# Moving bonus products, attention-output copy and gate products in the RWKV stage of a decoder step

## The diff under test

In TensorE's queue the bonus products go ahead of the turn of the last attention row; the gates' products go from the head of the next block to behind the first level of tile 0, into banks 6 and 7 in place of banks 4 to 7. In VectorE's queue the copy of the attention outputs goes from behind the bonus to behind the samples' decayed keys. In ScalarE's queue the copies of the gates go behind those of states and rows. The states' transposes take three banks in turn in place of four, the row turns wait for the copy of the attention outputs, and sg and g2 lie at a later address, since they are read later.

```diff
@@ -1006,13 +1006,13 @@
                     lastr = sbuf(st, "last_rows", [(1 + NB) * RT, P])
                     shT = sbuf(st, "shT", [P, RT, NB])
                     tw = sbuf(st, "tw", [64, TOK])
-                    sg = sbuf(st, "sg", [P, TOK])
                     t1 = sbuf(st, "kk", [P, 4, TOK])[:, :, :]
                     shrow = sbuf(st, "shrow", [NB, RPROJ])
                     lora = sbuf(st, "lora", [P, RDIM])
-                    g2 = sbuf(st, "g2", [P, RDIM])
                     t2 = sbuf(st, "kk_squares", [P, 4, TOK])[:, :, :]
                     rx = sbuf(st, "rx", [P, 3, RH, RD])
+                    g2 = sbuf(st, "g2", [P, RDIM])
+                    sg = sbuf(st, "sg", [P, TOK])
                     kF = sbuf(st, "kF", [P, 4, TOK])
                     bF = sbuf(st, "bF", [P, 4, TOK])
                     srow = sbuf(st, "srow", [RD, NB, RDIM])
@@ -1041,7 +1041,7 @@
                         return ps[bank][0:r, :].rearrange("p (h t) -> p h t", h=RH)
                     ROWS = [rowB[:, 0, :], rowB[:, 1, :], rowK[:, 0, :], rowK[:, 1, :], rowB[:, 2, :]]
                     ov_taken = sem("ov_taken")
-                    LOW_BANK, V_BANK, GATES = (0, 1, 2, 3, 4, 5, 0, 1), (4, 5, 7), (0, 1, 3, 2)
+                    LOW_BANK, V_BANK = (0, 1, 2, 3, 4, 5, 0, 1), (4, 5, 7)
 
                     def out_row(s, b):
                         s.wait_ge(weight_ready, b + 1)
@@ -1228,12 +1228,12 @@
                             values(b, 1)
                             new_values(b)
                             both_totals(b)
-                        turn_out(NB - 1)
                         t.wait_ge(bo_ready, 1)
                         t.wait_ge(kk_ready, 1)
                         for c in range(4):
                             mm = t.matmul(ps[c][:, 0:TOK], C("head_ones"), t2[:, c, :], start=True, stop=True)
                         mm.then_inc(bo_full, 1)
+                        turn_out(NB - 1)
                         turn_vs(2)
                         t.wait_ge(ol_ready, NB)
                         for pr_ in range(4):
@@ -1378,8 +1378,6 @@
                             for c in range(4):
                                 last = v.tensor_tensor(bonus[:, c, :], ps[c][:, 0:TOK], vT[:, c, :], ALU.mult)
                             last.then_inc(bonus_ready, 1)
-                            v.wait_ge(ov_full, 1)
-                            v.tensor_copy(mixT[:, 0:4, SEQ:TOK], ps[6][:, 256:512].rearrange("p (g t) -> p g t", g=4)).then_inc(ov_taken, 1)
                             v.wait_ge(ex_out, 2)
                             v.scalar_tensor_tensor(out=AR[:, :, 0, :], in0=kk, scalar=-1.0, in1=t3, op0=ALU.mult, op1=ALU.mult)
                             v.wait_ge(ex_out, 3)
@@ -1392,6 +1390,8 @@
                                     last = v.tensor_tensor(bks[:, n, c, :].rearrange("p (b t) -> p b t", t=DS), src[:, c, SEQ:TOK].rearrange("p (b t) -> p b t", t=DS),
                                                            wends[:, c, :].rearrange("p (b o) -> p b o", o=1).to_broadcast([P, NB, DS]), ALU.mult)
                             last.then_inc(bks_ready, 1)
+                            v.wait_ge(ov_full, 1)
+                            v.tensor_copy(mixT[:, 0:4, SEQ:TOK], ps[6][:, 256:512].rearrange("p (g t) -> p g t", g=4)).then_inc(ov_taken, 1)
 
                             def masked(dst, i, banks, ready):
                                 r = TILES[i][1]
@@ -1459,31 +1459,23 @@
                                     out_cols(s, NB - 1)
                                     s.activation(rowK[64:128, 2, :], ps[7][64:128, :], ACT.Copy)
                                 s.activation(rowV[0:r, i, :], ps[V_BANK[i]][0:r, :], ACT.Copy).then_inc(v_taken, 1)
-                            for n, c in enumerate(GATES):
-                                s.wait_ge(lo_full, 9 + n)
-                                s.activation(gT[:, c, :], ps[4 + c][:, 0:TOK], ACT.Copy).then_inc(lo_act, 1)
                             for q in range(NB):
                                 s.wait_ge(st_full, q + 1)
-                                s.activation(S0T[:, q, :, :], ps[4 + q % 4][:, 0:256].rearrange("p (c v) -> p c v", c=4), ACT.Copy).then_inc(st_free, 1)
+                                s.activation(S0T[:, q, :, :], ps[V_BANK[q % 3]][:, 0:256].rearrange("p (c v) -> p c v", c=4), ACT.Copy).then_inc(st_free, 1)
                             for n in range(5):
                                 s.wait_ge(row_full, n + 1)
                                 s.activation(ROWS[n], ps[6 + n % 2][:, :], ACT.Copy).then_inc(row_act, 1)
+                            for c in range(4):
+                                s.wait_ge(lo_full, 9 + c)
+                                s.activation(gT[:, c, :], ps[6 + c % 2][:, 0:TOK], ACT.Copy).then_inc(lo_act, 1)
 
                         @block.tensor
                         def _(t):
-                            t.wait_ge(tg_ready, 2)
-                            t.wait_ge(g2_in, 16)
-                            for n, c in enumerate(GATES):
-                                t.wait_ge(*(((v_taken, 1), (v_taken, 2), (v_taken, 3), (ov_taken, 1))[n]))
-                                t.matmul(ps[4 + c][:, 0:TOK], g2[:, c * P:(c + 1) * P], sg[:, :], start=True, stop=True).then_inc(lo_full, 1)
                             t.wait_ge(s_in, 16 * NB)
                             for n in range(NB):
-                                if n < 4:
-                                    t.wait_ge(lo_act, (9, 10, 12, 11)[n])
-                                else:
-                                    t.wait_ge(st_free, n - 3)
+                                t.wait_ge(*((v_taken, n + 1) if n < 3 else (st_free, n - 2)))
                                 for c in range(4):
-                                    mm = t.transpose(ps[4 + n % 4][:, c * RD:(c + 1) * RD], srow[:, n, c * P:(c + 1) * P], C("ident", RD, 0, RD))
+                                    mm = t.transpose(ps[V_BANK[n % 3]][:, c * RD:(c + 1) * RD], srow[:, n, c * P:(c + 1) * P], C("ident", RD, 0, RD))
                                 mm.then_inc(st_full, 1)
 
                             def pairs(i, src, banks):
@@ -1509,6 +1501,7 @@
                                 if i == 2:
                                     t.wait_ge(st_free, NB)
                                 pairs(i, bF, (2 * i, 2 * i + 1)).then_inc(pairs_full, 1)
+                            t.wait_ge(ov_taken, 1)
                             for n in range(5):
                                 t.wait_ge(*((k_ready, 4) if n < 4 else (bks_ready, 1)))
                                 if n >= 2:
@@ -1530,8 +1523,14 @@
                                     else:
                                         t.wait_ge(xt_ready, i + 1)
                                     level(i, 2 * i, lambda h, js: BM[js, i, h, 0, :], lambda h, js: X[js, i, h, :]).then_inc(t_full[i], 1)
+                                    if li == 0 and i == 0:
+                                        t.wait_ge(tg_ready, 2)
+                                        t.wait_ge(g2_in, 16)
+                                        for c in range(4):
+                                            t.wait_ge(*((row_act, 5 - c % 2) if c < 2 else (lo_act, 7 + c)))
+                                            t.matmul(ps[6 + c % 2][:, 0:TOK], g2[:, c * P:(c + 1) * P], sg[:, :], start=True, stop=True).then_inc(lo_full, 1)
                                 if li < 3:
-                                    t.wait_ge(*((keys_ready, li) if li else (row_act, 5)))
+                                    t.wait_ge(*((keys_ready, li) if li else (lo_act, 12)))
                                     pairs(li, kF, (6, 7)).then_inc(keys_full, 1)
                                 for i in tiles:
                                     t.wait_ge(t_ready[i], li + 1)
```

## The computation

```python
g = jax.nn.sigmoid(xg) @ p['g2']
kk = (k * p['k_k'])                       # normed per head
k = k * (1 + (a - 1) * p['k_a'])
y, S = rwkv7_scan(r, decay, k, v, -kk, kk * a, S0)
...
yn = yn + jnp.sum(r * k * p['r_k'], axis=-1, keepdims=True) * v      # the bonus
o_b = yn.reshape(B, T, RWKV_DIM) * g                                 # the gates
mix = jnp.concatenate([o_a, o_b], axis=-1) @ p['w_out']              # o_a: attention
```

## Where the time went without the edit

| what | value |
|---|---|
| median of 3 runs | 1768.41 us (1767.06 to 1769.4) |
| profiled execution, its own time | 1771.81 us |
| profiled execution, its span | 1769.8 us |
| mean granted TensorE clock | 0.976 |
| TensorE busy | 1692.3 us (96%) |
| VectorE busy | 640.1 us (36%) |
| ScalarE busy | 331.8 us (19%) |

### One profiled run, no edit

How to read it: one execution, slowest core, us unless ns; L and a number is a source line. 1 busy time by engine, 2 the same in 40 slices (tenths; PEclk the granted TensorE clock), 3 DMA queues, 4 the chain that set the end, 5 groups by cost and what they waited for, 6 DMA issues and landing times.

```text
span 1769.8 us, 43017 instructions
## 1 busy us (share of the span) xinstructions
PE 1692.3 (96%) x19692; PEld 1143.9 (65%) x19692; DVE 640.1 (36%) x1169; ACT 331.8 (19%) x542; POOL 97.9 (6%) x149
## 2 busy tenths in 40 slices
PE   6998998998999999989999999999999999999994
PEld 6966676888999999968435344353443534467373
DVE  4537657648655448556420120100201011010021
ACT  3212235024433334434100000000000000000001
POOL 0017310000000000000000000000000000010100
PEclk9999998999999999999899999999999999999997
DMA  9243631017544435164999999999999999999993
GB/s 278 79 130 107 185 109 19 3 51 217 167 143 144 154 109 160 56 213 134 359 409 417 416 417 417 414 417 415 417 417 407 417 405 413 416 399 417 387 416 133
DMA packets 173689, 477.03 MB, mean 270 GB/s; under 512 B 31290, under 2 KB 115804, under 8 KB 142612
## 3 DMA queue, kind: packets, MB, share of 16 engines
q1 hardware_dynamic: 169038, 459.87, 68.6%
q0 software_dynamic: 4272, 14.36, 2.5%
q10 hardware_dynamic: 198, 0.05, 0.0%
HBM read 461.54 MB, written 15.83 MB: 270 GB/s over the span
## 4 chain that ended last, share of the span: by engine, by line
PE 54%; ACT 1%; DMA 0%; DVE 0%; issue 0%; SPq 0%; POOL 0%; POOLq 0%; ACTq 0%; DVEq 0%
PE bank L2704 49%; PE bank L330 1%; PE bank L332 1%; PE bank L331 1%; PE bank L2555 1%; PE bank L2678 0%; DMA ring<-y_rows_dram,y_index 0%; PE bank L2641 0%; PE bank L2570 0%; PE bank L2634 0%; PE bank L2574 0%; PE bank L2672 0%; PE bank L2562 0%; DVE rowH L3106 0%; DVE rowH L3098 0%
## 5 line engine op out<-in xcount | busy, mean ns | idle before, releaser
L2704 PE MATMUL bank<-ring,x 128*32 128x512 f32 (+1 forms) x6144 | 588.8, 540 | 0.7 <-issue 0.6
L2704 PEld LDWEIGHTS bank<-ring,x 128*32 128x32 f32 x6144 | 227.4, 110 | 330.4 <-issue 318.5
L2704 PE MATMUL bank<-ring,hid 128*32 128x256 f32 x5376 | 292.8, 379 | 0.0
L2704 PEld LDWEIGHTS bank<-ring,hid 128*32 128x32 f32 x5376 | 186.7, 110 | 105.7 <-issue 2.5
L330 PE MATMUL bank<-x_hi,w_hi 128*128 128x320 f32 (+1 forms) x488 | 152.4, 312 | 0.0
L331 PE MATMUL bank<-x_lo,w_hi 128*128 128x320 f32 (+1 forms) x488 | 151.5, 310 | 0.0
L332 PE MATMUL bank<-x_hi,w_lo 128*128 128x320 f32 (+1 forms) x488 | 151.5, 310 | 0.0
L2172 DVE TENSOR_TENSOR w_lo<-ring,w_hi 128x2048 fp32r<-128x2048 f32 (+2 forms) x51 | 112.4, 2208 | 96.8 <-ACT w_hi L2094 96.6
L3057 DVE TENSOR_TENSOR hrow<-sil,bank 128x512 f32<-128x512 f32 (+1 forms) x48 | 26.9, 615 | 300.5 <-PE bank L2704 300.4
L2094 ACT ACTIVATE w_hi<-ring 128x2048 fp32r<-128x2048 f32 (+2 forms) x51 | 94.1, 1847 | 128.3 <-PE bank L332 125.9
L2829 ACT ACTIVATE sil<-bank 128x512 f32<-128x512 f32 (+1 forms) x48 | 22.6, 545 | 453.0 <-PE bank L2704 453.0
(11 more groups left out here) (583 smaller groups left out, 2123.7 us busy)
## 6 DMA issues: line engine op xcount, KB each, us to landing
ring<-in_moe_w_gu SPq DMA_DIRECT2D x128, 1024.0 KB
ring<-in_moe_w_down SPq DMA_DIRECT2D x112, 1024.0 KB
ring<-in_moe_w_gu SPq DMA_DIRECT2D x128, 768.0 KB
ring<-in_ffn_w_gu_even SPq DMA_DIRECT2D x44, 512.0 KB, 4.7
ring<-in_w_in_odd SPq DMA_DIRECT2D x12, 1024.0 KB, 5.5
ring<-in_ffn_w_down_even SPq DMA_DIRECT2D x10, 1024.0 KB, 5.6
proj_ring<-in_w_in_even SPq DMA_DIRECT2D x9, 1024.0 KB, 7.6
pages<-in_cache_mla SPq DMA_DIRECT2D x56, 144.0 KB
```

Source lines behind the costliest of these rows:

```text
L2704: mm = t.matmul(ps[banks[g3]][SL * y:SL * y + SL, 0:w], act[:, g3, k, :], m_ring[:, slot, at + y * w:at + (y + 1) * w], start=start, stop= ...
```

## Measured

New time over old: 0.9964, so close to no change.

The kernel after takes 1762.49 us (median of 13 runs, 1761.18 to 1772.03) against 1768.55 us before (13 runs, 1765.29 to 1778.7): 6.06 us less, ratio 0.9964 with a 95% interval of 0.9949 to 0.9979, which is 3.7 to 9.0 us.

The account below looks back on a forecast made before the run. The prediction took one chain handed between VectorE, ScalarE and TensorE as the bound, with weight DMA nearly idle. Savings of 6.6 + 3 - 0.3, about 9.3 us, gave 1759.0 us, between 1756.0 and 1764.5.

Parts of the forecast that it names:

- The bonus products can run ahead of the last attention row's turn, and VectorE will not wait for them: TensorE, behind the last attention totals: bonus products run at about 283.5 us, ready before VectorE comes at 286.4; wait was 3.54 us.
- All three of VectorE's waits on that chain go, 6.6 us: Before first masking: waits of 3.54 (bonus), 2.22 (attention outputs), 1.12 us (pair products); masking near 293 instead of 299.58.
- The copy of the attention outputs no longer holds the receptance product: VectorE, before the pair products: with the copy moved, the receptance product ends near 291 us instead of 297.07.
- The gates fit into TensorE's gap and the clock will not fall, about 3 us less some tenths: Behind tile 0's first level: 2.42 us of gates fill 2.79 us idle, costing at most tenths; full clock saves 3 us.
- Time taken from the chain reaches the end whole, since the stages behind start when this one ends: Stages behind the chain: they start when it ends, so its whole gain, about 9.3 us, should reach the kernel's end.

## Looking back

### Why the prediction came near, and which step failed

The forecast was 1759.0 us, between 1756.0 and 1764.5; measured are 1762.49, in the range and 3.5 us above the point.

The main cause of the outcome: the stage from the last attention total to the first update of the inverse became 8.51 us shorter (24.13 us in place of 32.64), by a shorter chain (5.80 us) and by a TensorE clock that no longer falls in the first levels (2.71 us). The forecast for this stage was 9.3 us. Of its 8.51 us the kernel shows 6.06, by the interval 3.7 to 9.0, so the times alone leave it open whether the whole of it reached the end.

- *The bonus products can run ahead of the last attention row's turn, and VectorE will not wait for them.* Right. They took 2.40 us and were done before VectorE came to them. Moved alone they shortened the chain to the first masking from 15.14 to 11.38 us.
- *All three of VectorE's waits on that chain go, 6.6 us.* This step failed in part. Two went (3.54 and 2.22 us); the third, for the first pair products, stayed at 1.26 us, because those still follow the attention products and the state turns on TensorE. They were forecast 6.9 us behind the reciprocal of the last attention total (291.3 against 284.44) and began 8.07 us behind it. So 5.80 us: the mechanism was right, this term 0.8 us too high, and that is all that the stage missed.
- *The copy of the attention outputs no longer holds the receptance product.* Right, but of weight only once the gates are out of the way: with the gates in front of the pair products the chain was 11.69 us with the copy moved and 11.38 with it in its old place. With bonus and gates moved, putting it back made the chain 1.26 us longer, 0.86 us of it as the pair products waited for the receptance product, and 0.40 by a lower clock; the kernel did not become slower by it (1761.59 us).
- *The gates fit into TensorE's gap and the clock will not fall, about 3 us less some tenths.* Right, and shown by leaving their products out: TensorE then idled 2.70 us, ran the next levels at the lower clock, and the stretch from first masking to first update grew from 14.79 to 17.35 us with less work in it. With the bonus products and the copy back in their old places and only the gates moved, it was 14.78. Together 2.71 us came of it, as forecast.
- *Time taken from the chain reaches the end whole, since the stages behind start when this one ends.* Open. In the pair of profiles it did not: the same work of the next stage took 19.63 us in place of 16.67. But the profile of before is the odd one: in six other kernels with the change or parts of it, profiled once each, that work took 18.14 to 18.17 us in five and 19.66 in one. What differs is how long the clock is half in it (in windows of 0.2 us): 6.8 us before, 10.2 us in the five, 13.7 us in the changed kernel and the one without gate products. In all eight profiles it falls during the narrow products of the samples' states, and in those two it falls once more, at the stage's start, behind 2.40 us of idle time. Products without use, put at the seam, which cut its idle time to 1.64 us, did not clearly make the kernel faster (1762.17 us). Over the seven kernels with the change or parts of it the stage in front was shorter by 39.5 us in all and the median times by 37.0 (by 8.5 and 6.1 with the change, 3.1 and 3.8 with the gates put back, 6.0 and 3.3 with their products left out). So most of such a gain reached the end, and the 2.96 us of the profile are not shown to be a price of the change.

In windows of half a microsecond over this next stage the granted clock is 0.50 or 1.00 in all eight profiles, but for the windows in which it changes. The Trainium skill, in "TensorE: Matmul & The Clock Gate", section "What's actually happening", names two states of this clock, 1.2 and 2.4 GHz, and says that how many products run at the lower one at a kernel's start differs between runs of one kernel. The two levels agree with these windows; each kernel here was profiled once. Of repeated runs there is the mean clock alone: in 23 runs of the kernel before on one chip it lay between 0.969, in the slowest run (1780.73 us), and 0.979, in the fastest (1766.84 us).

### What to carry to other kernels

In a chain that hands over between engines, look for the product whose inputs are ready while its engine idles, and for work that can move into a gap further on: here the gap paid twice, by the 2.4 us that left the chain and by about 2.6 us of clock that idling cost when the gate products were left out. Look at the edits of one change together, as a move may be worth nothing until another one clears the queue in front. And read more than one profile before a loss in a stage behind is put down to a change: here the same work took 16.67 to 19.66 us in eight profiles, by how long the clock was half.

### What the runs showed of the hardware

TensorE's granted clock fell with the engine shown busy: in all eight profiles it went to half during 128 products of 16 columns, 5.5 to 8.6 us behind the last idle time (1.64 us with the products without use at the seam, 2.40 in the others), with no idle time shown in between. And leaving out 2.68 us of TensorE's work made the stretch around it 2.55 us longer: behind an idle time of 2.70 us the clock was half, and a level of products took 1.86 us in place of 1.08. An idle time of one length was not always followed by the same clock: behind 0.80 us the pair products took 4.51 us at a clock of 0.62 with the copy alone put back, and 2.84 us at full clock with the gates alone moved; behind 2.40 us the next stage began at full clock in five profiles and at a mean of 0.63 and 0.66 in two.
